# Where the halves of a weight unit stand between the score, transpose and value products of attention, in branches A, B and C

## The edit

In A, B and C the weights by which the halves are dealt are put together per step: the point behind `scores` gets none, the point behind `flip` the sum of both. The number of halves given out up to a point is rounded down to an even one, so that high and low parts of a unit come together; the last share before the final point may end on a half. D is dealt as before. The instructions themselves, their banks and their semaphores stay.

```diff
                 weights = [4]
                 for j, (_, _, key, _) in enumerate(self.steps):
                     weights += [2, 3] if key else [3, 3] if j % 2 == 0 else [4, 4]
+                if b in "ABC":
+                    weights = weights[:1] + [x for j in range(J) for x in (0, sum(weights[2 * j + 1:2 * j + 3]))]
                 parts = [(w, part) for w in range(self.ahead, len(self.window)) for part in ("high", "low")]
                 inside = len(parts) - self.behind
                 self.points, total, done, upto = [], sum(weights), 0, 0
                 for weight in weights:
                     upto += weight
                     end = -(-inside * upto // total)
-                    self.points.append(parts[done:end])
-                    done = end
+                    if b in "ABC" and end < inside:
+                        end -= end % 2
+                    self.points.append(parts[done:end] if weight else [])
+                    done = end if weight else done
                 self.points.append(parts[done:])
```

## The program it belongs to

```python
q, k, v = heads(u @ w_in[:, seg])           # per branch
s = einsum('bhqd,bhkd->bhqk', q, k) * HEAD_DIM ** -0.5
p = softmax(s)      # A: softmax(s1) - lam * softmax(s2); B: + bias; D: + mask and sink
o = einsum('bhqk,bhkd->bhqd', p, v)
acc += sigmoid(u @ w_gate[i]) * (o @ w_branch[i])    # all four, then acc @ w_out
```

## The kernel as it stood

| what | value |
|---|---|
| median of 3 runs | 2487.71 us (2482.51 to 2490.27) |
| time of the profiled execution | 2485.72 us |
| its span, first to last instruction | 2483.9 us |
| PE busy | 2426.2 us, 98% of the span |
| DVE, ACT busy | 1631.9 us, 1078.6 us |
| mean granted PE clock | 0.993 of full |

### One profiled run, no edit

The page is one execution under the profiler, slowest core; times in us unless marked ns, Lnnn a source line. Parts: engine busy times, 40 slices in busy tenths (PEclk is TensorE's granted clock), DMA queues, the critical chain, the costliest instruction groups (busy, mean ns, idle before and its releaser), DMA issues.

```text
span 2483.9 us, 32994 instructions
## 1 busy us (share of the span) xinstructions
PE 2426.2 (98%) x12940; PEld 1994.7 (80%) x12940; DVE 1631.9 (66%) x2860; ACT 1078.6 (43%) x1898; POOL 29.6 (1%) x43
## 2 busy tenths in 40 slices
PE   9999999999999999999999999999999999989998
PEld 7888888877767676788888898888888788778887
DVE  5889886354556457688898874333366466578875
ACT  5222235355455435462222352222355565556444
POOL 0000000000000000000000000000001000000000
PEclk9999999999999999999999999999999999999999
DMA  6665553212312122226655523222334243233554
GB/s 266 235 219 207 194 190 123 97 64 68 105 65 77 60 77 77 81 81 220 217 208 193 192 80 105 99 94 90 100 121 139 77 162 119 85 119 119 188 181 157
DMA packets 97642, 332.54 MB, mean 134 GB/s; under 512 B 10960, under 2 KB 12112, under 8 KB 95824
## 3 DMA queue, kind: packets, MB, share of 16 engines
q1 hardware_dynamic: 97488, 330.43, 38.4%
HBM read 324.10 MB, written 6.29 MB: 133 GB/s over the span
## 4 chain that ended last, share of the span: by engine, by line
PE 90%; ACT 3%; DVE 3%; DMA 1%; issue 1%; SPq 0%; DVEq 0%; ACTq 0%
PE ps L355 26%; PE ps L346 21%; PE ps L347 21%; PE ps L380 4%; PE ps L799 4%; PE ps L1705 3%; PE ps L1680 3%; PE ps L1690 3%; ACT w_high L329 1%; PE ps L867 1%; DVE w_low L335 1%; DMA mod_first<-in_mods_first 1%; DMA raw<-in_weights 1%; PE ps L372 1%; PE ps L366 1%
## 5 line engine op out<-in xcount | busy, mean ns | idle before, releaser
L335 DVE TENSOR_TENSOR w_low<-raw,w_high 128x1024 fp32r<-128x1024 f32 (+1 forms) x488 | 551.7, 1138 | 441.4 <-ACT w_high L329 440.6
L329 ACT ACTIVATE w_high<-raw 128x1024 fp32r<-128x1024 f32 (+1 forms) x488 | 481.0, 990 | 687.8 <-DMA raw<-in_weights 687.4
L346 PE MATMUL ps<-u_high,w_high 128*128 128x512 f32 (+1 forms) x1904 | 694.0, 372 | 4.0 <-DVE acc L1952 2.7
L347 PE MATMUL ps<-u_low,w_high 128*128 128x512 f32 (+1 forms) x1904 | 686.1, 368 | 0.0
L355 PE MATMUL ps<-u_high,w_low 128*128 128x512 f32 (+1 forms) x2496 | 540.8, 361 | 1.3 <-DVE w_low L335 1.2
L355 PEld LDWEIGHTS ps<-u_high,w_low 128*128 128x128 f32 x2496 | 423.2, 189 | 90.6 <-issue 18.9
L346 PEld LDWEIGHTS ps<-u_high,w_high 128*128 128x128 f32 x1904 | 358.6, 188 | 88.3 <-issue 16.5
L347 PEld LDWEIGHTS ps<-u_low,w_high 128*128 128x128 f32 x1904 | 358.9, 189 | 58.1
L448 DVE CUSTOM_DVE_ANT_0 ps<-mod_raw,c_all,smalls 128x1024 f32<-128x1024 f32 x256 | 319.5, 1290 | 0.9 <-DMA mod_raw<-in_mods 0.2
L346 PE MATMUL ps<-hid_high,w_high 128*128 128x512 f32 x462 | 179.7, 389 | 0.0
L347 PE MATMUL ps<-hid_low,w_high 128*128 128x512 f32 x462 | 179.7, 389 | 0.0
(11 more groups left out here) (232 smaller groups left out, 2791.5 us busy)
## 6 DMA issues: line engine op xcount, KB each, us to landing
raw<-in_weights SPq DMA_DIRECT2D x360, 512.0 KB, 3.5
mod_raw<-in_mods SPq DMA_DIRECT2D x128, 512.0 KB, 4.0
raw<-in_weights SPq DMA_DIRECT2D x64, 384.0 KB, 2.9
raw<-in_weights SPq DMA_DIRECT2D x64, 320.0 KB, 3.0
mod_first<-in_mods_first SPq DMA_DIRECT2D x8, 1024.0 KB, 19.7
h_kept<-h SPq DMA_DIRECT2D x16, 256.0 KB, 2.0
na_bias<-in_na_rows SPq DMA_DIRECT2D x16, 256.0 KB, 4.0
h<-h_kept SPq DMA_DIRECT2D x2, 2048.0 KB, 8.5
```

The costliest lines, as they stand in the source:

```text
L329: act.activation(w_high[s][:, 0:width], raw[s][:, 0:width], ACT.Copy).then_inc(high_made.sem, 1)
L335: dve.tensor_tensor(w_low[s][:, 0:width], raw[s][:, 0:width], w_high[s][:, 0:width], ALU.subtract).then_inc(low_made.sem, 1)
L346: pe.matmul(o, w_high[s][:, w], x_high(x), start=first and a == 0, stop=False)
L347: pe.matmul(o, w_high[s][:, w], x_low(x), start=False, stop=False)
```

## Measured

Run time went up by 0.98%.

| what | before | after |
|---|---|---|
| median of 4 runs each | 2485.27 us | 2510.18 us (2506.99 to 2511.74) |
| ratio, 95% interval | | 1.0098 [1.0086, 1.0109] |
| profiled execution, its span | 2485.72, 2483.9 us | 2510.07, 2508.3 us |
| PE busy | 2426.2 us | 2429.0 us |

The change makes the kernel 1.0% slower, 24.9 us; the forecast was 20.3 us slower, 2508.0, in a range of 2494 to 2522. In the profiled executions the difference is 24.3. (The median of before is here that of four runs, the three known and one beside the kernel after.)

The account below looks back on a forecast made before the run. PE was taken to bound the kernel. Branch terms, net of the seams' gain, 8.0 + 3.7 + 1.6 + 0.3 + 4.0 + 1.2 = 18.8, plus 1.5 for one clock fall, 20.3: 2487.7 + 20.3 = 2508 us, range 2494 to 2522.

Parts of the forecast that it names:

- The bound and the sign: Whole kernel: PE, busy 98% of the span, bounds it; no instruction is added or removed; about 20 us slower.
- The replay of the chain: Gaps in A, B, C: PE waits for bare softmax; A's score(2) idles 2.5, flip(1) 1.0; layer 0 net 8.0, 3.7, 1.6.
- D's 0.56: Alternative yardstick from branch D, two scores in flight: with 0.56 for all, five gaps and three starts fall to about 6.
- the chain is the same: A, layer 1: PE waits earlier for flip(0), later not for score(3); 0.3 us net.
- Rival 1: Gaps: chain stays covered, with no split between maximum, exponentials and scaling; only gains stay, -9.5, 2478 us; chance 0.04.
- B of layer 1: Waits of 0.8 at flip(1), 2.1 for the one bank, 1.1 at step 7; 4.0 us net of seams.
- The seams: Score to mix or flip in A, B, C: fewer weight products between fp32 products; gain 5.1 us, between 3.5 and 6.5.
- The clock: Behind PE's new idles the granted clock can fall to 1.2 GHz; one fall counted, 1.5 us, bounds none and six.
- The third rival: Clock falls at each idle of 2 us or more, six places, 10 to 20 us; 2517 to 2527; chance 0.12.
- The rule on transposes: Flips beside gaps: if transposes don't count as PE activity, the clock falls at every gap; size as in the third rival.
- The prediction's own test: Loops: if PE's busy time grows with the clock at 0.50 for more than 4 us, it was the clock.

Follow-up runs that it names:

- the run with the shorter maximum: Changed kernel, but in A the row maximum is taken over the first quarter of the keys only; 2506.31 us, 1.0079.
- the run of B and C alone: Kernel before with the change in branches B and C only, A dealt as before; 2500.96 us, 1.0062.
- the run without gaps: Kernel before with B and C's halves laid out by hand behind flips only, at least a half behind every flip; 2479.05 us, 0.9970.
- the run with half a unit early: Changed kernel with the first unit's high part put behind the first scores where that place was empty (B, C); 2510.03 us, 1.0089.
- A alone: Kernel before with the change in branch A only, B and C dealt as before; 2500.75 us, 1.0061.

## Looking back

### Why the prediction was right, and which term was not

**The bound and the sign.** PE bounds both kernels, the change moves work and takes none away, and the gaps cost more than the seams give. Right, by every row above.

**The replay of the chain.** Right to 0.3 us at each place in layer 0. A: 2.5 and 1.0 forecast, 2.46 and 0.84 measured; 2.3 and 2.26; 1.65 and 0.45 against 1.60 and 0.24; 1.2 against 1.02. B: 2.9 and 1.05 against 2.98 and 0.78; 0.35 and 0.75 against 0.47 and 0.48; 1.1 against 1.11. C: 2.2 and 0.45 against 2.24 and 0.39. That the sum for A is 0.7 too high (8.0 against 10.5 - 3.2 = 7.3) is these small differences. The choice of 2 to 2.5 over D's 0.56 was the right one, for the reason given, one pair of banks; but B's and C's starts, with two, were as long, because there both pairs are filled at once and nothing stands behind them. There was luck in the yardstick for it, the 2.09 before score(3) of A in layer 1: that wait is not the bare chain. DVE's timeline of the kernel before, behind score(2) at 1912.38:

```profile
1915.87 1.22 DVE L335 TENSOR_TENSOR w_low<-raw,w_high 128x1024 fp32r<-128x1024 f32 x1
1917.01 1.22 DVE L2000 TENSOR_REDUCE stat<-ps 128x2 f32<-128x1024 f32 x1
```

The maximum starts 3.5 behind the end of its score, with two weight splits and a scaling ahead of it on DVE. What carries the forecast is the replay of A's first steps, which the run with the shorter maximum confirms for layer 0. For A of layer 1 the forecast has the sum right (0.3, idle +0.4), and not the make-up: "the chain is the same" leaves out the split that stands ahead of the scaling, some 2.1 of the new 2.49. (Rival 1's ground, no split between maximum and scaling any more, fails there too.) The sums hold to 0.1: A's 9.2 less 1.1 is 8.1, entered as 8.0.

**B of layer 1.** The three waits of 0.47 for the bank (the first at 2048.67, below), 0.69 for the last one (2088.52) and 1.21 at step 7 (2081.29) came as forecast (0.47, 0.65, 1.1). The 0.8 before flip(1) is hidden in the profile after, since the clock had fallen and score(2) took 2.08; without that fall, in the run of B and C alone, it is 0.91. First that run, then the kernel after:

```profile
2033.09 1.09 PE L1694 MATMUL ps<-smalls,prob 128*128 128x128 f32 x8 [1.95 <-DVE prob L2039]
...
2036.15 1.09 PE L1694 MATMUL ps<-smalls,prob 128*128 128x128 f32 x8 [0.91 <-DVE prob L2039]
```

```profile
2048.67 0.38 PE L346 MATMUL ps<-u_high,w_high 128*128 128x256 f32 x1 [0.47 <-ACT gate L1757]
```

Not counted was the inside of a gap: flip, score and flip directly behind one another. PE's timeline of the kernel after, step 2:

```profile
2054.66 1.09 PE L1694 MATMUL ps<-smalls,prob 128*128 128x128 f32 x8
2055.69 1.13 PE L1684 MATMUL ps<-k_all,q_all 64*128 64x512 f32 x4
2056.96 1.06 PE L1694 MATMUL ps<-smalls,prob 128*128 128x128 f32 x8
```

The flip is 1.03 long up to the score, where a flip before a weight product takes 0.85 (661.89 to 662.74 in the run without gaps), and the score 1.27 in place of 1.06: 0.4 at each of the gaps behind steps 2 and 4, 0.8 in all. Of the score's 0.21, 0.15 is a wait of flip for ACT's copy of the step before, too short for the idle column. The gap behind step 0 lies in the fall of the clock. So this is two thirds of the +1.2 of the rest column; what makes up the remainder was not followed.

**The seams.** Forecast 5.1, between 3.5 and 6.5. In the run without gaps they give 5.0; in the change itself 3.6 net, after the 1.2 by which B of layer 1 is longer. The term was well sized, and its place right (B and C of layer 0, C of layer 1).

**The clock was mis-sized.** One fall, 1.5, was counted; there were five, 7.9. Without clock the sum of 18.8 stands against 27.5 - 7.9 = 19.6. The step that failed is "of the new idles two are as long as the worse; I count one fall". I had taken the length of the idle time as the measure, from one fall and one idle time without a fall; the runs show falls behind 1.60 (597 in the run with half a unit early), 1.96, 2.26, 2.46, 2.49 and 2.98, and behind 2.24 in C none in the kernel after and one in the run of B and C alone. The third rival, a fall at each idle time of 2 us or more, was nearer in number (six), and at its upper end too dear: nearly all falls in the loops last 3.4 us and cost 1.5 to 1.7. By luck 3.2, 2.5 of it clock, came back in stages that the change doesn't touch, so the time of 2510 lies only 2 from the forecast. In the second measurement, on another chip, the change cost 28.4 (2513.36 against 2484.93), 8 more than forecast.

**The rule on transposes.** The Trainium skill, "TensorE: Matmul & The Clock Gate", Part 4: PE-mode transpose, states that a transpose doesn't count as PE activity in the same way as other matmuls. Read as in the prediction, with the flips as good as idle and a fall at every gap, this is not what happens here. The prediction's row at 2020.2 ends where its flips begin; from 2023.3 to 2030.0 the clock was at 1.00 too. In the kernel after the clock fell at some gaps and not at others: behind 719 in B (0.47 and 0.48 with a flip on either side), at 596 in A and behind C's 2.24 the granted clock stayed at 1.00. No run here puts transposes alone against idle time, so the statement itself is neither shown nor refuted.

**What should have shown it.** PE's busy time was to be 5 smaller and is 2.8 larger; the seams gave less, and the clock added 7.9 in the loops and took some back outside them. The prediction's own test (busy time growing at 0.50 for more than 4 us in the loops) points to the clock. The span is 24.3 larger, 20 forecast.

### What to carry to other kernels

Work that lies between the stages of a serial chain is cover before it is a cost at its seams: price the gaps that a new dealing leaves before the seams that it saves, and look at the start of each stage by itself. Here the saving was real (5 us) and was to be had by dealing at least half a unit to every step, and a whole one to the first, in place of rounding to whole units. Look also at what a moved piece brings along on the other engines: here a half unit brings a weight split, and where that stands ahead of a scaling it makes a wait of its own (1.60). Where PE waits for 2 us and more, count a fall of the clock as a second price, 1.5 us for each here: almost certain behind 2.45 to 2.98, about even behind 1.89 to 2.26. Products without use in such a wait took the falls away.

### What the runs showed that was not expected

- A fall of the clock depends on more than the idle time before it. The same instructions with the same wait (D's first flip, 1.89; B's in layer 1, 1.96) had a fall in some kernels and none in others; with products in the waits of A, B and C, D's had one in the first profile and none in the second. C's 2.24 had one at 810.0 and none at 819.7. In two profiles of the kernel after, the falls in the loops stand at the same five waits.
- Therefore the times of parts don't add up to better than some 3 to 7 us here: A alone and B and C alone cost 31.4 together, both at once 24.9 in one measurement and 28.4 in the other. Less the estimate of what the clock took, they do (18.4 against 19.3).
- Adding work to the bounding engine made the kernel 8.4 us faster.
